# Two layers written out, and the closing norm and stores taken by token tile

**Trace summary.** How to read it: one execution, slowest core, us unless ns; L and a number is a source line. 1 busy time by engine, 2 the same in 40 slices (tenths; PEclk the granted TensorE clock), 3 DMA queues, 4 the chain that set the end, 5 groups by cost and what they waited for, 6 DMA issues and landing times.

```text
span 1202.1 us, 16445 instructions
## 1 busy us (share of the span) xinstructions
PE 1166.7 (97%) x5608; PEld 962.9 (80%) x5608; DVE 732.0 (61%) x921; ACT 550.8 (46%) x694; POOL 105.1 (9%) x91
## 2 busy tenths in 40 slices
PE   4999999999999999999999999999999999999996
PEld 3888888778888888888878888887888888888885
DVE  4655557765765765555575555587567567655554
ACT  4443445445544444444444344454555435444442
POOL 2500002410200010000010000214002001000000
PEclk9999999999999999999999999999999999999998
DMA  8975565644344465565646555755434435665551
GB/s 255 264 248 178 179 219 197 205 146 141 107 157 174 142 206 179 187 197 179 203 159 212 175 181 194 253 176 171 145 109 138 158 140 175 210 188 196 181 185 35
DMA packets 146163, 214.68 MB, mean 179 GB/s; under 512 B 7616, under 2 KB 112192, under 8 KB 145856
## 3 DMA queue, kind: packets, MB, share of 16 engines
q1 hardware_dynamic: 143584, 209.02, 53.2%
q0 software_dynamic: 1920, 3.20, 1.2%
q10 hardware_dynamic: 608, 1.80, 0.6%
HBM read 212.89 MB, written 4.19 MB: 181 GB/s over the span
## 4 chain that ended last, share of the span: by engine, by line
PE 66%; issue 26%; DVE 4%; ACT 1%; POOL 1%; DMA 1%; SPq 0%; DVEq 0%; ACTq 0%; POOLq 0%
PE bank L991 20%; PE bank L993 20%; PE bank L992 20%; PE bank L1153 2%; PE bank L1126 1%; PE bank L1055 1%; DMA raw<-ffn_w_up_dram 1%; DVE gates L807 1%; PE bank L1138 1%; DVE gates L808 1%; PE bank L1116 1%; DVE gates L810 1%; ACT w_hi L496 1%; PE bank L1026 1%; ACT qk_raw L609 0%
## 5 line engine op out<-in xcount | busy, mean ns | idle before, releaser
L694 DVE TENSOR_TENSOR w_lo<-raw,w_hi 128x2048 fp32r<-128x2048 f32 x191 | 442.3, 2318 | 241.2 <-ACT w_hi L496 241.2
L496 ACT ACTIVATE w_hi<-raw 128x2048 fp32r<-128x2048 f32 x191 | 365.3, 1916 | 249.0 <-PE bank L993 235.1
L991 PE MATMUL bank<-w_hi,a_hi 128*128 128x512 f32 (+1 forms) x1152 | 461.2, 400 | 4.6 <-DVE w_lo L968 3.8
L993 PE MATMUL bank<-w_hi,a_lo 128*128 128x512 f32 (+1 forms) x1152 | 447.3, 388 | 0.0
L992 PE MATMUL bank<-w_lo,a_hi 128*128 128x512 f32 (+1 forms) x1152 | 446.4, 387 | 0.0
L991 PEld LDWEIGHTS bank<-w_hi,a_hi 128*128 128x128 f32 x1152 | 217.0, 188 | 50.5 <-issue 8.9
L993 PEld LDWEIGHTS bank<-w_hi,a_lo 128*128 128x128 f32 x1152 | 216.8, 188 | 45.9
L992 PEld LDWEIGHTS bank<-w_lo,a_hi 128*128 128x128 f32 x1152 | 217.4, 189 | 39.1
L991 PE MATMUL bank<-w_hi,hT_hi 128*128 128x512 f32 x352 | 137.9, 392 | 0.4 <-DVE hT_lo L785 0.4
L993 PE MATMUL bank<-w_hi,hT_lo 128*128 128x512 f32 x352 | 137.1, 389 | 0.0
L992 PE MATMUL bank<-w_lo,hT_hi 128*128 128x512 f32 x352 | 137.0, 389 | 0.0
(11 more groups left out here) (87 smaller groups left out, 713.8 us busy)
## 6 DMA issues: line engine op xcount, KB each, us to landing
raw<-ffn_w_up_dram SPq DMA_DIRECT2D x176, 512.0 KB, 4.8
raw<-w_in_dram SPq DMA_DIRECT2D x92, 512.0 KB, 4.4
raw<-ffn_w_down_dram SPq DMA_DIRECT2D x88, 512.0 KB, 4.0
raw<-w_out_dram SPq DMA_DIRECT2D x16, 512.0 KB, 3.6
raw<-w_branch_b_dram SPq DMA_DIRECT2D x8, 512.0 KB, 4.1
bias_rows<-na_rel_bias_dram POOLq DMA_DIRECT2D x24, 128.0 KB, 5.9
gain<-gains_dram SPq DMA_DIRECT2D x6, 512.0 KB, 5.5
bias<-bias_rows SPq DMA_DIRECT2D x2, 1536.0 KB, 8.7
```

Of the source, the lines that this page charges most:

```text
L496: act.activation(w_hi[slot][:, :], raw[slot][:, :], ACT.Copy).then_inc(hi_done, 1)
L694: dve.tensor_tensor(w_lo[slot][:, :], raw[slot][:, :], w_hi[slot][:, :].bitcast(F32), ALU.subtract).then_inc(lo_done, 1)
L991: pe.matmul(dst, s_hi, m_hi, start=start, stop=False)
L993: return pe.matmul(dst, s_lo, m_hi, start=False, stop=stop)
```

**Old kernel.**

- time, median of 3 runs: 1205.28 us
- span of the profiled execution: 1202.1 us
- TensorE matmul busy: 1166.7 us, 97%
- VectorE, ScalarE, GpSimd busy: 61%, 46%, 9%
- last matmul of the program, start and length: 1191.52 us, 0.39 us
- an add to `x` (L707) or a scaling (L714) of a quarter: 0.69 us
- a sum of squares (L514), with its readout: 0.63 us, ended 0.72 us after its start
- GpSimd's power (L419); its other four operations: 0.69 us; 0.20 us each
- four stores, first and last issue: 1196.1 us, 1198.0 us
- a store, from issue to landing, least, median, most: 3.1, 3.5, 3.7 us

**Task.**

```python
def rms_norm(x, g):
    x32 = x.astype(jnp.float32)
    y = x32 * lax.rsqrt(jnp.mean(x32 * x32, axis=-1, keepdims=True) + RMS_EPS)
    return (y * g.astype(jnp.float32)).astype(x.dtype)

def swiglu(x, w_up, w_down):
    gate, up = jnp.split(x @ w_up, 2, axis=-1)
    return (jax.nn.silu(gate) * up) @ w_down

def reference(x, ...):
    for l in range(DEPTH):          # DEPTH = 2
        x = x + 0.5 * swiglu(rms_norm(x, ffn1_norm[l]), ffn1_w_up[l], ffn1_w_down[l])
        x = x + hybrid_mixer(rms_norm(x, mix_norm[l]), w_in[l], ...)
        x = x + 0.5 * swiglu(rms_norm(x, ffn2_norm[l]), ffn2_w_up[l], ffn2_w_down[l])
    return rms_norm(x, final_norm)
```

**Modification.** All five streams now loop over the layers in Python, so that both layers stand in the instruction stream, with layer numbers as constants; the branches at the end of a layer are gone, and the next layer's input stage is the ordinary one that the other phases use. The hardware loops over chunks inside each feed-forward stay. In the very last down product the quarters come as tile 0's two halves, then tile 1's (`GROUP_END`). The last norm is made for each token tile by itself: VectorE adds the two half sums and epsilon in one operation, GpSimd takes the power, VectorE multiplies the tile. Each tile's two stores are issued by SyncE and ScalarE, one each.

```diff
--- before.py
+++ after.py
@@ -200,6 +200,7 @@
         xT_lo = sem("xT_lo")
         squares_done = sem("squares_done")
         pool_chain = sem("pool_chain")
+        end_mean = sem("end_mean")
         numbers_set = sem("numbers_set")
         rstd_ready = sem("rstd_ready")
         up_done = sem("up_done")
@@ -249,6 +250,12 @@
         out_written = sem("out_written")
 
         GROUP4 = ((0, 0), (1, 0), (0, 1), (1, 1))
+        GROUP_END = ((0, 0), (0, 1), (1, 0), (1, 1))
+        LAST = DEPTH * PHASES
+
+        def groups(ph):
+
+            return GROUP_END if ph == LAST else GROUP4
 
         def residues(rows):
 
@@ -273,7 +280,6 @@
             return P if GROUP_HEADS <= h < DIL_HEADS else SEQ
 
         def unit_used(eng, l, at, u, c=None):
-
 
             n = l * L_UNITS + at + u + 1 + RING
             eng.wait_ge(split_free, n if c is None else n + c * 3)
@@ -368,7 +374,7 @@
 
             sp.dma_start(gain[:, 0:NB], gains[0, 0:NB].partition_broadcast(P)).then_inc(first_gain, 16)
             sp.dma_start(ident, consts[:, C_IDENT:C_ALL]).then_inc(ident_loaded, 16)
-            with sp.Fori(0, DEPTH) as l:
+            for l in range(DEPTH):
                 feed_forward(0, l, F1_AT, l * PHASES + 1)
 
                 sp.wait_ge(bias_spread, 16 * DEPTH * 2 * BIAS_ROWS)
@@ -399,8 +405,9 @@
                     unit(n0 + m, m % RING, rows_unit(w_out, l, k0))
                     m += 1
                 feed_forward(1, l, F2_AT, l * PHASES + 3)
-            for r in range(STRIDE):
-                sp.wait_ge(result_ready, r * RUN // P + 1)
+            for t in range(TT):
+                sp.wait_ge(result_ready, t + 1)
+                r = t * P // RUN
                 sp.dma_start(residues(out)[r, :, :], stream_part(xg, r)).then_inc(out_written, 16)
             sp.wait_ge(out_written, 16 * STRIDE)
 
@@ -448,7 +455,7 @@
                         dst = bias_rows[l, GRID_W * a:GRID_W * (a + 1), :, r, :].rearrange("q h k -> h q k")
                         pool.dma_start(dst, src).then_inc(bias_spread, 16)
             pool.wait_ge(consts_loaded, 16)
-            with pool.Fori(0, DEPTH) as l:
+            for l in range(DEPTH):
 
                 pool.wait_ge(bias_loaded, l * 16 + 16)
                 rows = bias[:, :, :, :].rearrange("p h r k -> p (h r) k")
@@ -470,7 +477,11 @@
                 ya = y[:, :, 0:GROUP_HEADS * HD].rearrange("p t (h d) -> p h t d", h=GROUP_HEADS)
                 pool.tensor_tensor(ya, og[0], og[2], ALU.add).then_inc(y_dil_done, 1)
                 norm_factors(l * PHASES + 2)
-                norm_factors(l * PHASES + 3)
+                if l < DEPTH - 1:
+                    norm_factors(l * PHASES + 3)
+            for t in range(TT):
+                pool.wait_ge(end_mean, t + 1)
+                pool.tensor_tensor(rstd[:, t:t + 1], mean_sq4[:, t:t + 1], minus_half[:, t:t + 1], ALU.pow).then_inc(rstd_ready, 1)
 
 
         @block.scalar
@@ -502,16 +513,17 @@
                 act.activation(a_hi[:, 4 * n:4 * n + 4, t * P:(t + 1) * P],
                                bank[TR[g % 2]][:, :].rearrange("p (k s) -> p k s", k=4), ACT.Copy).then_inc(xT_hi, 1)
 
-            def sum_squares(ph, g, last=False):
-
-                t, n = GROUP4[g]
-                if last:
-                    act.wait_ge(x_updated, ph * 4)
+            def sum_squares(ph, g):
+
+                t, n = groups(ph)[g]
+                if ph == LAST:
+                    act.wait_ge(x_updated, (ph - 1) * 4 + g + 1)
                 else:
                     act.wait_ge(xg_ready, ph * 4 + g + 1)
                 if g >= 2:
                     act.wait_ge(squares_done, ph * 4 + g - 1)
-                act.activation(squares[:, g % 2 * NB:(g % 2 + 1) * NB], x[:, t, n * NB:(n + 1) * NB], ACT.Square, scale=2 * D ** -0.5,
+                act.activation(squares[:, g % 2 * NB:(g % 2 + 1) * NB], x[:, t, n * NB:(n + 1) * NB], ACT.Square,
+                               scale=(1 if ph == LAST else 2) * D ** -0.5,
                                accum_out=half_sums[:, n, t:t + 1]).then_inc(squares_done, 1)
 
             def input_begin(ph):
@@ -529,16 +541,13 @@
 
             def next_hi(l, f, at, u):
 
-                if f == 0:
+                if f == 0 or l < DEPTH - 1:
                     hi(l, at, F_UNITS + u)
-                else:
-                    with act.If(DEPTH - 1 - l):
-                        hi(l, at, F_UNITS + u)
 
             def feed_forward(l, f, at):
                 ph = l * PHASES + 2 * f
                 ff = l * 2 + f
-                if f == 1:
+                if ph > 0:
                     input_begin(ph)
                 input_end(l, ph, at)
 
@@ -662,20 +671,17 @@
                 act.wait_ge(x_loaded[t], 16 * P // RUN)
                 sum_squares(0, t)
             sum_squares(0, 2)
-            with act.Fori(0, DEPTH) as l:
+            for l in range(DEPTH):
                 feed_forward(l, 0, F1_AT)
                 mixer(l)
                 feed_forward(l, 1, F2_AT)
-
-                ph = l * PHASES + PHASES
-                sum_squares(ph, 0)
-                with act.If(DEPTH - 1 - l):
-                    transposed_hi(ph, 0)
-                sum_squares(ph, 1)
-                sum_squares(ph, 2)
-                with act.If(DEPTH - 1 - l):
-                    transposed_hi(ph, 1)
-            sum_squares(DEPTH * PHASES, 3, last=True)
+            for g in range(4):
+                sum_squares(LAST, g)
+            for t in range(TT):
+                act.wait_ge(result_ready, t + 1)
+                r = t * P // RUN + 1
+                act.dma_start(residues(out)[r, :, :], stream_part(xg, r)).then_inc(out_written, 16)
+            act.wait_ge(out_written, 16 * STRIDE)
 
 
         @block.vector
@@ -735,16 +740,17 @@
 
             def end_groups(l):
 
-                ph = l * PHASES + PHASES
-                dve.wait_ge(gain_loaded, ph * 16 + 16)
-                for g in range(3):
-                    scaled(ph, g, update(l, ph, L_UNITS, g))
-                with dve.If(DEPTH - 1 - l):
-                    transposed_lo(ph, 0)
-                scaled(ph, 3, update(l, ph, L_UNITS, 3))
-                with dve.If(DEPTH - 1 - l):
-                    transposed_lo(ph, 1)
-                    lo(l, L_UNITS, 1)
+                dve.wait_ge(gain_loaded, LAST * 16 + 16)
+                for t in range(TT):
+                    for n in range(2):
+                        g = 2 * t + n
+                        scaled(LAST, g, update(l, LAST, L_UNITS, g))
+                    dve.wait_ge(squares_done, LAST * 4 + 2 * t + 2)
+                    dve.scalar_tensor_tensor(mean_sq4[:, t:t + 1], half_sums[:, 0, t:t + 1], EPS, half_sums[:, 1, t:t + 1],
+                                             ALU.add, ALU.add).then_inc(end_mean, 1)
+                    dve.wait_ge(rstd_ready, LAST + t + 1)
+                    dve.wait_ge(xg_ready, LAST * 4 + 2 * t + 2)
+                    dve.tensor_scalar(xg[:, t, :], xg[:, t, :], rstd[:, t:t + 1], None, ALU.mult).then_inc(result_ready, 1)
 
             def input_end(l, ph, at):
                 transposed_lo(ph, 2)
@@ -753,16 +759,13 @@
 
             def next_lo(l, f, at):
 
-                if f == 0:
+                if f == 0 or l < DEPTH - 1:
                     lo(l, at, F_UNITS)
-                else:
-                    with dve.If(DEPTH - 1 - l):
-                        lo(l, at, F_UNITS)
 
             def feed_forward(l, f, at):
                 ph = l * PHASES + 2 * f
                 ff = l * 2 + f
-                if f == 1:
+                if ph > 0:
                     input_groups(l, ph, at)
                 input_end(l, ph, at)
                 dve.wait_ge(rstd_ready, ph + 1)
@@ -972,16 +975,11 @@
             scaled(0, 2)
             scaled(0, 3)
             lo(0, F1_AT, 1)
-            with dve.Fori(0, DEPTH) as l:
+            for l in range(DEPTH):
                 feed_forward(l, 0, F1_AT)
                 mixer(l)
                 feed_forward(l, 1, F2_AT)
-
-                end_groups(l)
-            dve.wait_ge(rstd_ready, DEPTH * PHASES + 1)
-            for t in range(TT):
-                dve.wait_ge(xg_ready, DEPTH * PHASES * 4 + t + 3)
-                dve.tensor_scalar(xg[:, t, :], xg[:, t, :], rstd[:, t:t + 1], None, ALU.mult).then_inc(result_ready, 1)
+            end_groups(DEPTH - 1)
 
 
         @block.tensor
@@ -1057,7 +1055,7 @@
 
                 def down(c, slot, start, stop, between=None):
 
-                    for g, (t, n) in enumerate(GROUP4):
+                    for g, (t, n) in enumerate(groups(ph + 1) if stop else GROUP4):
                         if n == 0:
                             pe.wait_ge(hT_lo_done, ff * 2 * CHUNKS + c * 2 + t + 1)
                         if g == 3 and between is not None:
@@ -1095,11 +1093,8 @@
 
             def next_transposes(l, f, ph):
 
-                if f == 0:
+                if f == 0 or l < DEPTH - 1:
```

(5 more changed lines are left out.)

**Forecast.** TensorE was taken to bound the kernel, its matmuls filling 97% of the span. The forecast was 1205.28 - 1.85 (border) - 1.0 (end), about 1202.4 us, 8 times in 10 between 1201.0 and 1204.0 us.

**Outcome.** Change in run time: -0.19%.

The changed kernel takes 1203.05 us (median of 14 runs, 1201.92 to 1203.62) against 1205.32 us for the kernel before beside it (14 runs, 1204.62 to 1206.11): 2.27 us or 0.19% faster, ratio 0.9981 with a 95% interval of 0.9973 to 0.9989. It is faster beyond doubt; on which side of 0.2% it lies the interval does not decide.

What follows compares the result with a forecast made beforehand.

Steps and rivals of the forecast that it cites:

- The border: Between the two layers: written out, it should be like the other phases' entries, 1.06 + 0.79 = 1.85 us saved.
- idle "issue" time: At the layer border: TensorE's transposes start after 1.29 us, usually 0.23 us, read as the layer loop's jump back.
- The second gap: Layer border, transposes to matmul: ScalarE's late weight split makes TensorE wait; 1.14 us where the previous group takes 0.35 us.
- The end: After the last matmul: tile 1's product at about 5.1 us, both its stores issued at once, 1.0 us saved, landing times unchanged.
- TensorE's work is left alone: Whole kernel: the change can only win where TensorE stands still, at the layer border and after the last matmul.
- the strongest way to the other side: Layer 1's feed-forwards: code twice as long is fetched anew, costing 2.4 us on each of two, ending at 1207.2 us.

**Why the prediction was right in direction and too large by 0.6 us.**

The prediction was 1202.4 us, 2.85 us faster, in a range of 1201.0 to 1204.0 us; measured were 1203.05 us and 2.27 us. It gave 0.62 to a gain of over 0.2%; the gain is 0.19% (ratio 0.9981, 0.9973 to 0.9989), which falls just within 0.2%, to which it gave 0.34.

**The main cause of the measured gain** is that TensorE and ScalarE no longer turn back in a loop at the border of the layers, about 1.6 us, and that the end behind the last matmul is 1.3 us shorter because the last stores are issued sooner, less some 0.4 to 0.5 us given back in the mixers. In the two kernels profiled side by side the span fell by 2.33 us: 1.51 at the border, 1.29 at the end, and 0.43 lost inside the layers. Against the 2.85 us the border was some 0.3 us short, the end 0.3 us over, and the 0.43 us were not reckoned. That the total missed by 0.6 us only is in part luck, as the error at the end had the other sign.

**The border, predicted 1.85 us, measured 1.5 to 1.7 us.** The border runs from the last matmul of layer 0 to the second half of layer 1's first product. The reading of the idle "issue" time there as the loop's jump back held, as far as loop and branch were taken out together: with TensorE's stream alone written out its first gap, from the last matmul to the next transposes, went from 1.1 to 1.3 us to the usual 0.23 us, and with ScalarE's alone its 2.4 us of idle time disappeared. The Trainium skill says the same of a branch whose target is not among the code pages on hand: execution stops for the fetch (Runtime: NRT & Kernel Launch, section "Instruction fetch mechanics"). The traces agree in part: TensorE stalls by 0.8 to 1.1 us and ScalarE by 2.2 to 2.4 us, and the DMA queues of the kind "instruction" carry six pieces of code around the border of the kernel before and none there in the changed kernel. What share of a stall the loading makes up is not shown; in the first profile TensorE's load was over at 603.93 us, and its gap began with the matmul at 604.33 us. The term was oversized for two reasons. TensorE's jump is not the same in each execution: the gap was 1.28, 1.09 and 1.07 us in three profiles, and the sum took the longest. And with the jump gone the next wait shows: from the first transposes to the first product it is now 0.54 instead of 0.40 us.

**Which jump causes which gap.** The second gap lies between the last transposes of the border and the matmul behind them, 1.1 us where 0.35 us is usual. The prediction put it down to ScalarE's jump alone. The runs showed a chain: TensorE's jump delays the transposes, ScalarE's copy of them, and then ScalarE's jump. With TensorE's stream alone written out the second gap fell too, from 1.1 to 0.68 us, so that TensorE's stream alone gave 1.2 to 1.4 us of the border and ScalarE's alone 0.8 to 1.0 us, where both gave 1.5 to 1.7 us.

**The end, predicted 1.0 us, measured 1.3 us.** The mechanism held: the norm was made for each token tile by itself, tile 0's stores were out early, and tile 1's two, in two queues, were issued together; a store landed after 2.9 to 3.7 us, before after 3.1 to 3.7 us. The term was undersized because tile 1's product came 0.4 us sooner than reckoned, 4.7 us after the end of the last matmul instead of 5.1 us. VectorE began tile 1's adds 0.3 us after that end instead of 0.5 us, the squares were there after 3.1 instead of 3.4 us, and the factor 0.8 us behind them instead of 1.0 us, as the power of one column took 0.55 us and that of two 0.69 us before. The two queues do here what the Trainium skill says of them, save issue time and nothing else, as all queues share the same DMA engines (Trainium Kernel Development and Optimization, section "Key Constraints"). The landing times above agree. The new order of the quarters, the norm by tile and the second queue were not tried apart. By the issues of 0.47 to 0.55 us in the changed kernel, a last store in the same queue would be issued about 0.5 us later; by this estimate the second queue gives some 0.5 us of the 1.3 us, and tile 0's stores being out of the way the rest.

**What the prediction did not have** is a cost inside the layers. It said that TensorE's work is left alone and time can only be won where it stands still. But TensorE's six waits for the rotated queries and keys went from 7.5 us in total to 7.9 or 8.0 us in each of the five profiles in which ScalarE was written out, and stayed at 7.5 us in the three in which it was not. This step failed: 0.4 to 0.5 us came back there. ScalarE's copy of the weights to their high part started 0.08 us after the matmul that frees its buffer, where it had been 0.02 us; that a wait which became an instruction of its own causes this is read from the chain and was not tried. What the prediction named as the strongest way to the other side, longer code that is loaded anew and costs 2.4 us in each feed-forward of layer 1, did not happen: layer 1 is 0.1 to 0.6 us longer over all profiles, start and end apart. The kernel with the loop loads code anew for layer 1 too; over the whole profile its instruction queues carried 51 or 52 pieces, those of the changed kernel 42.

**What stays open.** Two profiles are longer inside layer 0 by more than the mixers' waits. With TensorE's stream alone written out (579.47 us) one subtraction of VectorE took 5.60 us, 4.9 us at the same place in the other profiles, and held up TensorE by about 0.7 us; why it did is not known. In the first profile of the changed kernel (579.28 us) a unit of weights landed late once more near 50 us: ScalarE waited 6.62 us for it, and 5.80 us in the second, and TensorE lost 0.35 us. I count both with the spread of single executions.

**What to carry to other kernels.**

Look for idle time put down to issue where a large loop turns back, on every engine: here the one turn back over a whole layer stalled one engine for about 1 us and another for over 2 us, and the two stood in a chain, so that taking out the first moved the second forward. A change of the loop also changes where the waits sit; read the waits inside the loop again afterwards, not only at its border. At the end of a program count the stores that are still to be issued after the last result: here the last of four in one queue was issued 6.5 us after the start of the last matmul, and 5.1 us after it where two had gone earlier and the other two stood in two queues, while the norm by tile brought the last product forward by less than 0.1 us.

**What the runs showed of the hardware.**

The same jump in the same code took TensorE 0.2 us less in a second execution (gap of 1.28 and 1.09 us), and the code loaded ahead of it came in 1.17 and 0.91 us. Six pieces of code were loaded where the layer loop turned back, and none there in the written-out kernel. ScalarE's idle time at its jump was 2.43 and 2.42 us in two profiles of the kernel before but 2.16 us with TensorE's stream written out. A wait that was its own instruction let ScalarE start 0.08 us after the releasing matmul instead of 0.02 us. The first loads of eight executions set the 41st matmul anywhere from 25.64 to 27.62 us, a spread nearly as large as the gain in question.
